# 110 matrix products that nothing reads, issued on TensorE among the scan and attention stages of the first half

## The edit

A job `W` is begun ahead of the first scan stage of the first half of the first layer, and finished behind that half's `attn1`. It has 110 steps on TensorE, and each is one product of the 128x128 identity with 512 columns of the tokens `x`, written to PSUM bank 7. No instruction reads that bank for what these products wrote. The plan's weights lay them out over the stages.

```diff
+def spare_tensor(pe, W):
+
+    G, n = W
+    for i in range(n):
+        yield i + 1.0
+        pe.matmul(G.bank[7][:], G.ident[:], G.x[:, 0, 0:BANK], start=True, stop=True)
+
+
+SPARE = {"PE": spare_tensor}
...
                         G.yaT = keep("yaT", [P, XT, H.n_out])
+                        if (l, H.i) == (0, 0):
+                            G.beside.begin("W", Job(SPARE, (G, SPARE_COUNT), float(SPARE_COUNT), PLAN_SPARE, ORDER_FIRST))
...
                             attention_prompt(nc, G, S, l, t, j, j == 0, [(wm[:], gate_weights(G, l))] if j == 1 else [], f"attn{j}")
+                    if (l, H.i) == (0, 0):
+                        G.beside.finish("W")
...
+SPARE_COUNT = 110
+PLAN_SPARE = {"ssd": 30, "ssmout": 20, "qkv": 20, "attn0": 35, "attn1": 70}
```

## The computation

```python
def layer_forward(x, pos, lw, conv_prefix, h0, paged):
    xn = rms_norm(x, norm1_g)
    z, xbc, dt_raw, q, k, v, iq, ik, iw, gate_a, gate_b = jnp.split(xn @ w_in, _in_offsets(), axis=-1)
    y_a, h_new, conv_new = mamba2_branch(z, xbc, dt_raw, conv_prefix, h0, ...)       # the scan, in chunks of 128 tokens
    ...
    y_b = dsa_prompt(q, k, v, iq, ik, iw)                                            # indexer, top 128 keys, attention
    mixed = jax.nn.sigmoid(gate_a) * (y_a @ w_branch_a) + jax.nn.sigmoid(gate_b) * (y_b @ w_branch_b)
    x = x + (mixed @ w_out).astype(x.dtype)
    x = x + peer_ffn(rms_norm(x, norm2_g), peer_wq, peer_keys, peer_u, peer_v)       # rows of experts, gathered by token
    return x, k, v, ik, h_out, conv_new
```

## Where the time went without the edit

| | before |
|---|---|
| median of 3 runs | 5554.57 us (5540.15 to 5554.66) |
| profiled execution, device time | 5553.32 us |
| its span in the trace | 5551.6 us |
| mean granted TensorE clock | 0.869 of full |
| TensorE products busy | 4303.1 us (78%) |
| VectorE busy | 3538.2 us (64%) |
| ScalarE busy | 1214.3 us (22%) |
| GpSimd busy | 2477.7 us (45%) |

### One profiled run, no edit

One profiled execution on the slowest core, in us unless ns is written; L12 is line 12 of the kernel. 1 busy time (PEld: TensorE's weight loads), 2 busy tenths in 40 slices (PEclk: granted clock), 3 DMA queues, 4 the chain that ended last, 5 costly groups with the idle time before them and its releaser, 6 DMA issues. The chain is left out here.

```text
span 5551.6 us, 50287 instructions
## 1 busy us (share of the span) xinstructions
PE 4303.1 (78%) x15868; PEld 2639.8 (48%) x15868; DVE 3538.2 (64%) x7830; ACT 1214.3 (22%) x3036; POOL 2477.7 (45%) x2215
## 2 busy tenths in 40 slices
PE   7955886668678989589677786968778798767777
PEld 6334775543334766263344575553344476223333
DVE  4055648866678546686676868966668754844444
ACT  2042311121332112120432311121233211111111
POOL 0000010166455544546565333456655553577776
PEclk9975997689788999899898898988888899888888
DMA  4310641489788987789889876689878797799999
GB/s 142 117 62 29 236 151 43 150 282 346 261 274 270 328 291 271 276 307 375 289 299 319 322 247 221 204 295 341 300 261 278 269 360 264 258 371 409 409 409 360
DMA packets 583999, 1484.68 MB, mean 267 GB/s; under 512 B 60616, under 2 KB 251688, under 8 KB 581320
## 3 DMA queue, kind: packets, MB, share of 16 engines
q0 software_dynamic: 307200, 1115.82, 55.6%
q1 hardware_dynamic: 261272, 331.39, 18.0%
q10 hardware_dynamic: 15264, 34.26, 1.6%
HBM read 1435.37 MB, written 45.93 MB: 267 GB/s over the span
## 5 line engine op out<-in xcount | busy, mean ns | idle before, releaser
L2747 PE MATMUL duo<-vring,diag 128*128 128x512 f32 (+1 forms) x2976 | 1516.1, 660 | 397.0 <-DMA vring<-in_peer_v,eidx 169.0
L2619 POOL DMA_INDIRECT uring<-in_peer_u,eidx x981 | 1147.4, 1170 | 1117.6 <-DVE uring L2655 661.4
L2700 POOL DMA_INDIRECT vring<-in_peer_v,eidx x1024 | 1127.5, 1101 | 1035.9 <-PE duo L2747 471.8
L2747 PEld LDWEIGHTS duo<-vring,diag 128*128 128x128 f32 (+1 forms) x2976 | 593.9, 209 | 1199.9 <-issue 955.0
L2655 DVE SCALAR_TENSOR_TENSOR uring<-uring,xr 128x1024 f32<-128x1024 f32 x795 | 958.6, 1221 | 200.9 <-DMA uring<-in_peer_u,eidx 177.0
L689 PE MATMUL duo<-wx,xT 128*128 128x512 f32 (+3 forms) x1440 | 607.7, 580 | 32.2 <-PEq L133 32.1
L2780 DVE SCALAR_TENSOR_TENSOR x_tok<-vring,wt,x_tok 128x1024 f32<-128x1024 f32 x296 | 385.3, 1302 | 94.2 <-DMA vring<-in_peer_v,eidx 67.8
L2728 ACT ACTIVATE diag<-ident,wt 128x128 f32<-128x128 f32 x728 | 269.6, 395 | 742.0 <-PE duo L2747 677.9
L689 PEld LDWEIGHTS duo<-wx,xT 128*128 128x128 f32 (+1 forms) x1440 | 240.1, 178 | 387.1 <-issue 386.0
L2655 DVE SCALAR_TENSOR_TENSOR uring<-uring,duo 128x1024 f32<-128x1024 f32 x201 | 245.4, 1221 | 264.5 <-DMA uring<-in_peer_u,eidx 263.9
L533 PE MATMUL duo<-xT,wx 128*128 128x264 f32 (+1 forms) x1536 | 357.5, 397 | 36.6 <-ACT newcols L556 30.3
(11 more groups left out here) (471 smaller groups left out, 5262.4 us busy)
## 6 DMA issues: line engine op xcount, KB each, us to landing
wx<-in_w_in SPq DMA_DIRECT2D x32, 2048.0 KB
wx<-in_w_in SPq DMA_DIRECT2D x48, 1024.0 KB, 8.2
wm<-in_w_in SPq DMA_DIRECT2D x32, 1024.0 KB, 11.4
wm<-in_w_branch_a SPq DMA_DIRECT2D x32, 1024.0 KB, 11.2
wq<-in_peer_wq SPq DMA_DIRECT2D x32, 1024.0 KB, 7.8
tokm<-tout ACTq DMA_DIRECT2D x64, 256.0 KB
eb<-decays SPq DMA_DIRECT2D x32, 512.0 KB, 4.4
s_h<-in_state_ssm SPq DMA_DIRECT2D x32, 512.0 KB, 9.2
```

Of the source, the lines that this page charges most:

```text
L2619: pool.indirect_dma_start(out=E.rings.urows[K % E.ur], out_offset=None, in_=table, in_offset=bass.IndirectOffsetOnAxis(ap=E.tiles[q][3][:, ...
L2700: pool.indirect_dma_start(out=E.rings.vrows[K % E.vr], out_offset=None, in_=table, in_offset=bass.IndirectOffsetOnAxis(ap=E.tiles[q][3][:, ...
L2747: mm = pe.matmul(G.bank[6 + c][0:m, :], G.diag[:, R % DR, 0:m], E.rings.vrows[K % E.vr][:, c * BANK:(c + 1) * BANK], start=first, stop=las ...
```

## Expected

From the first scan to the end of attn1 the stages' semaphore chains were taken to set the pace, with TensorE often idle and at half clock. Gains and losses nearly cancelled to 3 us of gain: 5552 us, range 5530 to 5580.

## Timing with the edit

New time over old: 1.0035, so close to no change.

The kernel with the change took 5561.32 us (median of 8 runs, 5554.56 to 5579.97), the kernel before beside it 5544.54 us (8 runs, 5531.56 to 5554.66). The ratio is 1.0035 with a 95% interval of 1.0022 to 1.0049: slower by 12 to 27 us (5544.54 us times 0.0022 and 0.0049). The mean granted clock rose, from 0.869 to 0.883 in the profiled executions.

The account below looks back on a forecast made before the run.

Parts of the forecast that it names:

- The spares between the scan's own products cost 2 to 6 us: In the scans: added products standing between the scan's own products were counted as a loss of 2 to 6 us.
- Those left at the ends of ssmout and qkv cost about 4 us: At the ends of ssmout and qkv: added products left over there were counted as a loss of about 4 us.
- A warm attention gains 0 to 5 us, less about 4 us for the first pairs: In attn0 and attn1: full clock gains 0 to 5 us; first pairs, run before the clock has risen, lose about 4.
- A full clock at the transposes and the start of the mix gives another 5 to 8 us: At the transposes and the first products of the mix: running at full clock gains another 5 to 8 us.
- 1.7 us, and 0.85 us at full clock: On TensorE: estimated time of one added 128x512 product, 1.7 us at half clock and 0.85 us at full.
- 423 ns: In attention: time of a 128x128 product at half clock; four of these were taken for one added product.
- 847 ns: In the scan: average time of its 128x512 products over both clock levels, set beside the estimate for an added product.
- I put 3 us of gain: Whole kernel: gains and losses of the added products nearly cancel, leaving 3 us of gain.
- The rival named for slower: Both attentions stay at half clock: some 25 added products cost about 43 us less 10 hidden, 5588 us; slower 0.24.

## Afterwards

### Why the prediction was wrong

It put 5552 us (5530 to 5580) and no change as the likeliest. The time, 5561.32 us, lies in the range, but the kernel became slower by 0.35% (0.22 to 0.49%). That the likeliest time is only 9 us off is in part luck: its base was the median of three runs, 5554.57 us, 10 us above the median of eight beside the change (5544.54). It forecast 3 us of gain, and 17 us of loss were measured.

**The main cause.** The added products stand in TensorE's program order ahead of products that VectorE waits for in the scan. VectorE's wait for the scan's last product of each group grew from 3.2 to 14.4 us over the two scans, which grew by 6.1 and 5.6 us, 11.7 of the 20.6 us lost between the first scan and the mix. With the scan's 27 products alone the scans lost 13.0 us and the kernel took 1.0027 times the time of before (1.0015 to 1.0040); without them the scans lost 1.4 us. The next largest part, 7.5 us, lies in ssmout and qkv: after ssmout 1 the next block began 3.82 us behind VectorE's last evacuation in place of 1.03.

**"The spares between the scan's own products cost 2 to 6 us": the step that failed.** The term was right in kind and mis-sized, 11.7 us measured. The prediction gives no working for it; laying the 13 to 14 products of a scan along its groups would have given one. In scan 1 seven of them stood between the first group's products and the last group's: two took 3.73 us at half clock, the other five some 0.87 us each, 8 us together; the scan lost 6.1. VectorE and TensorE take turns there, so little of it was hidden.

**"Those left at the ends of ssmout and qkv cost about 4 us".** 7.5 us were lost there, in the run without the scan's products 6.5. A stage's block is left when TensorE is through too, and the last two to three products come due only behind its last transposes.

**"A warm attention gains 0 to 5 us, less about 4 us for the first pairs".** This held: the granted clock went from 0.50 to 1.00 through most of both attentions and they lost 1.3 us together. A pair of attn1 (from the transposes of one pair of heads to those of the next) took 4.75 us at half clock without added products (the prediction had about 4) and 4.25 to 4.31 at full clock with two. In the kernel before:

```profile
514.55 1.06 PE L1177 MATMUL duo<-ident,s 128*128 128x128 f32 x4
...
519.30 1.06 PE L1177 MATMUL duo<-ident,s 128*128 128x128 f32 x4
```

In the kernel after:

```profile
553.14 0.61 PE L1177 MATMUL duo<-ident,s 128*128 128x128 f32 x4
553.59 1.88 PE L2788 MATMUL duo<-x_tok,ident 128*128 128x512 f32 x4
...
557.40 0.61 PE L1177 MATMUL duo<-ident,s 128*128 128x128 f32 x4
```

Half of 4.75 is 2.4, and the two take 1.9: the clock gave back what they cost, and little more. With the products made 128 columns wide the clock stayed at half and the attentions lost 11.6 us; with the attentions' 47 alone attn0 lost 4.7, since its first pairs ran before the clock was up.

**"A full clock at the transposes and the start of the mix gives another 5 to 8 us": this failed too.** The wait ahead of ssmout's transposes outlived the products in front of it, as the prediction said itself, and those of ssmout 1 took 3.68 us, against 3.67 before. Only those at the end of attention ran faster, 1.09 in place of 1.97 us. The first two groups of the mix took 7.1 in place of 9.6 us, and then the gain turned into a wait. The mix of the kernel before, in order of time:

```profile
550.06 6.18 PE L2215 MATMUL duo<-xT,wm 128*128 128x256 f32 x16 [1.10 <-PEq L133]
...
558.65 0.18 DVE L729 TENSOR_TENSOR s_dsp<-s_raw,dtb 8x32 f32<-8x32 f32 x1 [8.97 <-DMA s_raw<-tokm]
...
559.64 3.62 PE L2215 MATMUL duo<-yaT,wm 128*128 128x256 f32 x16
...
563.34 3.72 PE L2215 MATMUL duo<-yaT,wm 128*128 128x256 f32 x16
```

That of the kernel after:

```profile
571.73 3.69 PE L2215 MATMUL duo<-xT,wm 128*128 128x256 f32 x16 [0.41 <-PEq L133]
...
578.83 3.62 PE L2215 MATMUL duo<-yaT,wm 128*128 128x256 f32 x16
580.24 0.18 DVE L729 TENSOR_TENSOR s_dsp<-s_raw,dtb 8x32 f32<-8x32 f32 x1 [9.75 <-DMA s_raw<-tokm]
...
584.32 0.22 PE L1431 MATMUL duo<-ident,s_ea 8*128 8x8 f32 x1 [1.87 <-ACT s_ea L1457]
584.47 3.72 PE L2215 MATMUL duo<-yaT,wm 128*128 128x256 f32 x16
```

A product of the sample group's job stands in TensorE's order here and waits for ScalarE, whose input goes back to a load (`s_raw`) that is issued with the mix; VectorE's first work on it came 8.5 us after the mix's first product, and 8.6 us in the kernel before (580.24 less 571.73, 558.65 less 550.06), whatever the clock. The group behind it started at 584.47 us, 21.1 later than the 563.34 of the kernel before, where the mix's first product had come 21.7 later: of the 2.5 us that the mix had gained, 0.5 were left.

**"1.7 us, and 0.85 us at full clock" for an added product.** This held, with some luck in the working: two took 3.73 us at half clock, and one 0.87 us at full. But the 423 ns are the length of one transpose's record, and neighbouring ones overlap (four took 1.06 us, shown above), so four times 423 ns is not what four transposes take; and the 847 ns are the mean of one record of a 128x512 product, of which each leaves two (16 records for 8 products in the two scans).

**"I put 3 us of gain".** The middles of the prediction's own terms (4, 4 and 4 us of loss, 2.5 and 6.5 of gain) make 3 us of loss, not of gain: the sum was read towards the hoped side. With the scans at 11.7, the ends at 7.5, the attentions at 1.3 and the mix at 0 the sum is 20.5, the 20.6 us of the traces but for rounding. Against the middles the scans are 7.7 us more, the gain at the transposes and the mix 6.5 less, and the ends 3.5 more. The rival named for slower, both attentions left at half clock, is not what happened; the clock rose.

### What to carry to other kernels

Work that is issued to raise the clock is paid in the order of the engine that it stands on: count, stage by stage, how much of it lies in front of something another engine waits for, and how much behind the stage's last product. In this kernel it earned something only where the engine was both dense and at the lower clock, and there half of the dense work less its own time: in attn1 2.4 us a pair against 1.9. In the mix, what it earned went into a wait for another engine. Where the stage reaches the full clock by itself, as the scan does, it was loss alone.

### What was unexpected of the hardware

TensorE can be shown busy throughout and stay at the lower clock (1.2 GHz): in attn0 and attn1 with the narrow products it was busy 5.00 of 5.00 us at a granted clock of 0.50, stretch after stretch from 445 to 465 and from 520 to 555 us, while with products of 512 columns between the same pairs the rows show 1.00. The Trainium skill, "TensorE: Matmul & The Clock Gate" (What's actually happening), has sustained activity release the throttle; if the busy share of the profile is taken for that activity, this case's trace does not agree in these stretches, and the measurement decides. The narrow products differ from the wide ones in more than one way (their width and the TensorE time that they fill), and which of these left the clock down was not separated. The same page (Why this matters for your kernels) advises against idle gaps between bursts of matmuls, since the clock then falls back; there the trace agrees: behind the products issued early in attn1 TensorE stood idle for 6.93 us, and the granted clock went from 1.00 to 0.50 by its end.

The run with the attentions' products alone lost 5.2 us in the window and its timed runs (0.9997 to 1.0019) cannot tell that from nothing. Whether fewer products of full width could hold the clock through attention at less cost was not tried. One pair of attn1 in the kernel with all 110 products had a single one, at a clock that was already up, and took 3.39 us (545.50 to 548.89), 1.4 less than the 4.75 of the kernel before; whether one to each pair would keep the clock up, that does not show.
